# First stage of a two-layer inference step: the order of the first loads, and where the first two weight chunks are multiplied

## What was changed

The loads of the small vectors and constants move from SyncE's queue to ScalarE's, so that x and the conditioning tiles come first on SyncE's. Weight chunks 0 and 1 are loaded after the second and third conditioning tile, both ahead of the last one. `first_products` is no longer used in the first sub-layer. A new `start_products(slot, a, b)` multiplies one chunk for features a to b: both chunks for k = 0 to 3 between the conditioning products, and both for k = 4 to 7 after the last. `split_lo(0)` moves ahead of `first_copy(3)` and `split_lo(1)` behind `scaled(4..7)`, ahead of `first_copy(1)`; `split_hi(1)` moves ahead of xh 4 to 7.

```diff
@@ SyncE
-            (8 loads of vrow, load of cst)
             sp.dma_start(xin[:, 0, :], x_prompt[0]).then_inc(s_xin, 16)
...
-            for q in QUAD_ORDER:
-                if q == QUAD_ORDER[-1]:
-                    load_w1(0, 0, ffn_w1[0, 0], 0)
+            for o, q in enumerate(QUAD_ORDER):
                 for a in (0, 4):
                     sp.dma_start(first_ada[q][:, a:a + 4, :],
                                  src[:, a:a + 4, 512 * q:512 * q + 512]).then_inc(s_first[q], 16)
-            load_w1(1, 1, ffn_w1[0, 0], P)
+                if o in (1, 2):
+                    load_w1(o - 1, o - 1, ffn_w1[0, 0], (o - 1) * P)
@@ ScalarE
+            act.dma_start(cst[:, :], consts[:, 0:C_KEEP]).then_inc(s_cst, 16)
+            (8 loads of vrow)
             act.wait_ge(s_vt, 1)
...
                         if k:
                             split_hi(0, 0, 0, chunk_size(0))
+                            split_hi(1, 0, 1, chunk_size(1))
                         act.wait_ge(s_ada, 4 + k)
...
-                if m == 0:
-                    split_hi(1, 0, 1, chunk_size(1))
@@ VectorE
                     for k in range(4):
                         scaled(k)
                     first_bias(0)
+                    dve.wait_ge(s_ada, 4)
+                    for k in range(4):
+                        low(k)
+                    split_lo(0, 0, chunk_size(0))
                     first_copy(3)
                     first_bias(3)
                     dve.wait_ge(s_ada, 6)
...
                     for k in range(4, KT):
                         scaled(k)
-                    split_lo(0, 0, chunk_size(0))
+                    split_lo(1, 1, chunk_size(1))
                     first_copy(1)
-                    for k in range(4):
-                        low(k)
                     first_bias(1)
                     dve.wait_ge(s_ada, 8)
                     for k in range(4, KT):
                         low(k)
-                    split_lo(1, 1, chunk_size(1))
                     bounds()
@@ TensorE
+            def start_products(slot, a, b):
+
+                pe.wait_ge(s_lo, slot + 1)
+                for k in range(a, b):
+                    pe.wait_ge(s_xh, k + 1)
+                    for e in range(2):
+                        at_ = (e * KT + k) * P
+                        for i, w in enumerate((w_hi, w_lo)):
+                            nc.tensor.matmul(ps[2 * slot + e][:, 0:T], w[slot][:, at_:at_ + P], xh[:, k, :],
+                                             start=(k == 0 and i == 0), stop=False)
+                for k in range(a, b):
+                    pe.wait_ge(s_xl, k + 1)
+                    for e in range(2):
+                        at_ = (e * KT + k) * P
+                        last = nc.tensor.matmul(ps[2 * slot + e][:, 0:T], w_hi[slot][:, at_:at_ + P], xl[:, k, :],
+                                                start=False, stop=(k == KT - 1))
+                if b == KT:
+                    last.then_inc(s_used, 1)
...
-                first_products(s, [w1_weights(slot) for slot in range(2)])
+                if s:
+                    first_products(s, [w1_weights(slot) for slot in range(2)])
...
             first_turn(0)
+            start_products(0, 0, 4)
             first_sums(3)
             first_turn(3)
+            start_products(1, 0, 4)
             first_sums(1)
+            first_turn(1)
+            start_products(0, 4, KT)
+            start_products(1, 4, KT)
```

More of the change, by code:

```diff
@@ L435, in _ @@
         def _(sp):
[L436 to L445, removed]
             sp.dma_start(xin[:, 0, :], x_prompt[0]).then_inc(s_xin, 16)
@@ L627, in split_hi @@
                 nc.scalar.activation(w_hi[slot][:, 0:size], w_raw[slot][:, 0:size], ACT.Copy).then_inc(s_hi, 1)
+            flat = ada_b.rearrange("l (r q) -> (l r) q", q=P)
+            act.dma_start(cst[:, :], consts[:, 0:C_KEEP]).then_inc(s_cst, 16)
+            act.dma_start(vrow[:, 0, :], flat[0:P, :]).then_inc(s_vrow, 16)
+            act.dma_start(vrow[0:16, 1, :], flat[P:P + 16, :]).then_inc(s_vrow, 16)
+            act.dma_start(vrow[16:64, 1, :], norm_g.rearrange("l j (k q) -> (l j k) q", q=P)).then_inc(s_vrow, 16)
+            act.dma_start(vrow[64:72, 1, :], norm_f.rearrange("(k q) -> k q", q=P)).then_inc(s_vrow, 16)
+            act.dma_start(vrow[72:104, 1, :], hg_lb_logits.rearrange("l e (k q) -> (l e k) q", q=P)).then_inc(s_vrow, 16)
+            act.dma_start(vrow[104:105, 1, :], hg_norm_g).then_inc(s_vrow, 16)
+            act.dma_start(vrow[105:113, 1, :], c_ctx.rearrange("(k q) -> k q", q=P)).then_inc(s_vrow, 16)
+            act.dma_start(vrow[113:121, 1, :], c.rearrange("a (k q) -> (a k) q", q=P)).then_inc(s_vrow, 16)
             act.wait_ge(s_vt, 1)
@@ L1652, in first_products @@
                 for k in range(KT):
[L1653 to L1657, removed]
                     pe.wait_ge(s_xh, 8 * m + k + 1)
@@ L1661, in first_products @@
                             nc.tensor.matmul(outs[e], w, xh[:, k, :], start=(k == 0 and w is ws[0][e][0]), stop=False)
[L1662 to L1667, removed]
+                    if k == 0:
+                        pe.wait_ge(s_hi, n + 2)
+                    for e in range(2):
+                        nc.tensor.matmul(outs[2 + e], ws[1][2 * k + e][0], xh[:, k, :], start=(k == 0), stop=False)
+                for k in range(KT):
                     last = low(k)
@@ L1672, in first_products @@
                     for e in range(2):
-                        if m == 0:
-                            nc.tensor.matmul(outs[2 + e], ws[1][2 * k + e][0], xh[:, k, :], start=(k == 0), stop=False)
                         nc.tensor.matmul(outs[2 + e], ws[1][2 * k + e][1], xh[:, k, :], start=False, stop=False)
```

## The program it belongs to

```
def ada_params(cond, w, b):
    m = jax.nn.silu(cond) @ w + b              # cond: 2 vectors of 1024; w: 1024 x 9216
    return m.reshape(cond.shape[0], N_MOD, D_MODEL)

def modulated_norm(x, g, mod, j):
    return rms_norm(x, g) * (1 + scale) + shift   # scale, shift: rows 3j+1, 3j of mod

def half_ffn(x, mod, j, g, w1, w2):
    return x + 0.5 * gate_of(mod, j) * swiglu(modulated_norm(x, g, mod, j), w1, w2)

def swiglu(h, w1, w2):
    a, b = jnp.split(h @ w1, 2, axis=-1)       # w1: 1024 x 5632
    return (jax.nn.silu(a) * b) @ w2
```

## The kernel as it stood

| what | value |
|---|---|
| time before, median of 3 | 1667.59 us (1666.33 to 1670.86) |
| profiled execution, span | 1664.6 us |
| PE busy, whole span | 1612.3 us (97%) |
| x tiles issued (prompt, sample) | 4.40 and 4.88 us |
| first transpose of x, released by their landing | 12.26 us |
| conditioning product of tile 3 (16 matmuls) | 31.99 us, 1.93 us long |
| conditioning product of tile 0 (16 matmuls) | 26.55 us, 3.64 us long |
| copy of one conditioning result (`first_copy`) | 0.69 us |
| turn of one conditioning result (`first_turn`) | 1.05 us |

### One profiled run, no edit

How to read it: one execution, slowest core, us unless ns; L and a number is a source line. 1 busy time by engine, 2 the same in 40 slices (tenths; PEclk the granted TensorE clock), 3 DMA queues, 4 the chain that set the end, 5 groups by cost and what they waited for, 6 DMA issues and landing times.

```text
span 1664.6 us, 29429 instructions
## 1 busy us (share of the span) xinstructions
PE 1612.3 (97%) x11144; PEld 1560.8 (94%) x11144; DVE 1115.0 (67%) x1948; ACT 675.2 (41%) x907; POOL 144.9 (9%) x196
## 2 busy tenths in 40 slices
PE   5999999989999999999999999999999989999998
PEld 3999999978889999999999999989999889999998
DVE  4788876653547888866788887567677768734334
ACT  3444422434325434322543432256666534344222
POOL 0000000031010000000000000003122000000000
PEclk8999999999999999999999999999999999999999
DMA  9666655675334666555466655654332335544342
GB/s 314 177 189 177 189 160 170 196 204 188 122 103 143 195 184 188 166 167 170 127 191 185 184 162 173 179 174 144 104 102 84 109 102 148 155 127 126 109 134 73
DMA packets 349451, 261.87 MB, mean 157 GB/s; under 512 B 15305, under 2 KB 326978, under 8 KB 349378
## 3 DMA queue, kind: packets, MB, share of 16 engines
q1 hardware_dynamic: 326178, 191.09, 39.7%
q0 software_dynamic: 18432, 67.12, 12.1%
q10 hardware_dynamic: 4768, 2.62, 0.5%
HBM read 257.65 MB, written 3.15 MB: 157 GB/s over the span
## 4 chain that ended last, share of the span: by engine, by line
PE 88%; DVE 5%; ACT 2%; SPq 2%; DMA 1%; issue 1%; POOL 1%; DVEq 0%; POOLq 0%; ACTq 0%
PE bank L1528 25%; PE bank L1530 24%; PE bank L1529 24%; PE bank L1661 2%; PE bank L1546 1%; DVE w_lo L977 1%; PE bank L1676 1%; PE bank L1675 1%; PE bank L1558 1%; PE bank L1666 1%; SPq L499 1%; PE bank L1648 1%; ACT w_hi L627 1%; POOL bias L584 1%; DMA ada<-in_ada_w 1%
## 5 line engine op out<-in xcount | busy, mean ns | idle before, releaser
L977 DVE TENSOR_TENSOR w_lo<-w_raw,w_hi 128x2048 fp32r<-128x2048 f32 (+1 forms) x188 | 391.9, 2085 | 317.2 <-ACT w_hi L627 315.8
L1528 PE MATMUL bank<-xh,w_hi 128*128 128x384 f32 x1568 | 533.9, 340 | 4.6 <-DVE w_lo L977 3.4
L1530 PE MATMUL bank<-xh,w_lo 128*128 128x384 f32 x1568 | 525.1, 335 | 0.0
L1529 PE MATMUL bank<-xl,w_hi 128*128 128x384 f32 x1568 | 524.8, 335 | 0.0
L627 ACT ACTIVATE w_hi<-w_raw 128x2048 fp32r<-128x2048 f32 (+1 forms) x188 | 325.6, 1732 | 269.3 <-PE bank L1530 262.8
L1528 PEld LDWEIGHTS bank<-xh,w_hi 128*128 128x128 f32 x1568 | 294.6, 188 | 9.6 <-issue 7.1
L1529 PEld LDWEIGHTS bank<-xl,w_hi 128*128 128x128 f32 x1568 | 294.8, 188 | 0.4
L1530 PEld LDWEIGHTS bank<-xh,w_lo 128*128 128x128 f32 x1568 | 294.4, 188 | 0.0
L1000 DVE SCALAR_TENSOR_TENSOR acc<-ada,cond,acc 128x256 f32<-128x256 f32 x644 | 283.3, 481 | 9.8
L1528 PE MATMUL bank<-gg,w_hi 128*128 128x384 f32 x768 | 260.8, 340 | 0.0
L1530 PE MATMUL bank<-gg,w_lo 128*128 128x384 f32 x768 | 258.6, 337 | 0.0
(11 more groups left out here) (202 smaller groups left out, 1627.6 us busy)
## 6 DMA issues: line engine op xcount, KB each, us to landing
w_raw<-in_ffn_w SPq DMA_DIRECT2D x176, 512.0 KB, 4.9
ada<-in_ada_w POOLq DMA_DIRECT2D x128, 512.0 KB, 3.9
w_raw<-in_mix_w_in SPq DMA_DIRECT2D x56, 512.0 KB, 4.5
w_raw<-in_ffn_w SPq DMA_DIRECT2D x64, 384.0 KB, 3.7
w_raw<-in_ffn_w SPq DMA_DIRECT2D x64, 320.0 KB, 4.1
first_ada<-in_ada_w SPq DMA_DIRECT2D x8, 1024.0 KB, 12.8
w_raw<-in_mix_w_out SPq DMA_DIRECT2D x16, 512.0 KB, 4.5
bias<-in_na_rpb SPq DMA_DIRECT2D x16, 96.0 KB, 7.5
```

What stands on the lines that cost most here:

```text
L977: nc.vector.tensor_tensor(w_lo[slot][:, 0:size], w_raw[slot][:, 0:size], w_hi[slot][:, 0:size].bitcast(F32), ALU.subtract).then_inc(s_lo, 1)
L1528: nc.tensor.matmul(out, ah, bh, start=first, stop=False)
L1529: nc.tensor.matmul(out, ah, bl, start=False, stop=False)
L1530: return nc.tensor.matmul(out, al, bh, start=False, stop=last)
```

## Measured

Slower: a run takes 0.9% more time than it did.

The kernel became slower: 1684.32 us median (1682.14 to 1686.44) against 1666.96 us before (1665.41 to 1670.86), a ratio of 1.009 with a 95% interval of 1.0068 to 1.0112. The profiled execution has a span of 1684.8 us (1664.6 before), PE busy 1620.0 us (96%).

The account below looks back on a forecast made before the run. With TensorE busy 97% of the span, the steady loop's start was taken to decide: the alternating steps summed to 70 to 76 us instead of 61.1, 9 to 15 us later, never regained, giving 1679 us, range 1672 to 1686.

Parts of the forecast that it names:

- TensorE and VectorE alternate: Before the steady loop, half products and VectorE steps wait in turn; loop starts 9 to 15 us later; slower: chance 0.80.
- The loads decide nothing: Last conditioning tile still lands near 37.5 us, 1 MB more weights ahead using up its earlier start; no longer decides.
- The early gain: At the start, x tiles issued 3.5 us earlier; xh of features 0 to 3 starts near 30.5 instead of 33.99 us.
- The clock: Ahead of the loop: first 24 matmuls about 7 us at half clock, next 24 4 to 7, last 48 8.4 us.
- the steps from the copy of tile 1 to xh: Behind the product of tile 1: copy, turn, bias and xh of feature 4, 2.7 us, ahead of the last 48 matmuls.
- a faster outcome: Alternation hidden behind loads, both half chunks done at 37.5 us, loop start near 50.5 us, 1657 us; chance of faster 0.08.

## Review

### Why the prediction was right, and where its sum was too small

**The main cause.** The half products were put ahead of the conditioning products in TensorE's in-order stream, and each of them waits for VectorE. TensorE stood still for 8.85 us, multiplied half of chunk 0, and only then came to the product of conditioning tile 3; VectorE needed that product before it went on to the low part of chunk 1, while TensorE stood still for 5.40 us again; and the product of the last conditioning tile, which had landed at 37.91 us, started at 61.96 us behind the second half product. The steady loop started at 78.26 us instead of 61.09. With the new loads and the halved products kept, and only the conditioning products of tiles 3 and 1 (with the VectorE steps that belong to them) put ahead of the half products, the loop started at 62.03 us and the kernel took 1670.61 us, against 1684.32 us with the change and 1668.03 us before (ratio 1.001, 0.9995 to 1.0026). With tile 3 alone put ahead it was 66.78 us and 1672.62 us. So at the start of the loop tile 3 behind the first half product costs 11.5 us, and tile 1 behind the second 4.75 us; in the medians it is 11.7 and 2.0 us, and the second step is within the scatter. Each step moved instructions on TensorE and on VectorE together, so how much either engine's order costs alone stays open.

**Slower, because TensorE and VectorE alternate: right.** The prediction named this order as what decides, and its sequence of steps is the one of the chain. Products, copies, turns and scalings took about as long as foreseen (1.9, 0.7, 1.07 and 2.7 us), and nothing later gave the loss back: 17.17 us at the start of the loop, 17.36 us in the medians.

**The loads decide nothing: right.** The prediction had the last tile land at about 37.5 us, since its earlier start is used up by 1 MB of weights more ahead of it; it landed at 37.91 us. The new loads with the old order of products took 1669.37 us (ratio to before 1.0011, 0.9999 to 1.0022), with the loop at 61.05 us.

**The early gain: mis-sized.** The prediction let the normed x of features 0 to 3 follow the x tiles 3.5 us earlier, from 33.99 to 30.5 us. It came at 32.46 us, 1.5 us earlier. What was overlooked: on TensorE the transposes of the small vectors stand ahead of those of x. Moved to ScalarE's queue, and sharing the DMA engines with the x and conditioning tiles, the last vector load was issued at 5.15 us and landed 5.2 us later; before, the last load that these transposes wait for was issued at 4.00 us and they started at 6.59 us. So the first transpose of x went from 12.26 to 10.93 us only, though the later x tile, issued at 1.34 us, had landed 7.3 us later, at about 8.6 us:

```profile
xin<-in_x_sample SPq DMA_DIRECT2D x1, 1024.0 KB, 7.3
```

The Trainium skill, "DMA: Bandwidth & Descriptors", section "Queues, rings and completion order", says that ScalarE's and SyncE's queues use the same DMA engines, which take packets from them in turn; this trace agrees as far as it goes, with both queues active up to 10.4 us and the longer landing; it does not show single packets taking turns.

**The clock: right in kind, too small for the last group.** The prediction gave the first group of 24 matmuls about 7 us, the second 4 to 7, and the last 48 the 8.4 us of full clock. They took 6.25, 6.95 and 10.15 us, with a granted clock of 0.67, 0.59 and 0.85 over those stretches, each behind an idle or thinly used stretch. 96 matmuls at full clock take 16.8 us (8.60 us for 49), so the lower clock costs 6.5 us in all, more than a third of the loss, though the kernel before also paid some (its last conditioning product took 3.64 us instead of 1.9). It follows from the idling where this was tried: with TensorE kept busy by unused matmuls in its second idle stretch, the group behind it took 4.4 instead of 6.95 us. The other two groups still ran at 0.57 and 0.85 in that run, and its loop start was still 14.2 us later than before. The Trainium skill, "TensorE: Matmul & The Clock Gate", Part 1, calls the half clock the default state, which activity releases; the 0.58 of the idle stretch ahead of the second group and the 1.00 with the stretch filled agree with that.

**Not in the sum: the step into the loop.** With both chunks halved, chunk 0 is finished only one half product ahead of the loop, not a whole chunk (8.6 us) as before, and the low part of chunk 2 does not fit into it. TensorE waits 1.1 us there, in the changed kernel and in both kernels with conditioning products put ahead.

Summed up: the terms of the prediction add up to a loop start between 70.9 and 73.9 us, by whether the second group takes 4 or 7 us; the 76 us that it gave as the upper end has no term for its last 2 us. From 73.9 us, the first half product was 1.8 us later (37.7 foreseen, 39.51 measured), the first group 0.7 us shorter, the steps from the copy of tile 1 to xh 0.4 us longer (2.7 foreseen, 3.06 measured), the last 48 matmuls 1.7 us longer, and the step into the loop added 1.1 us; that gives the 78.26 us measured. So the loop start lay 2.3 us above the 70 to 76 us foreseen. The time, 1684.32 us against 1679, still fell inside the stated 1672 to 1686 us because that range is wider than 9 to 15 us of delay give (1677 to 1683 us).

**Where the gain went that a faster outcome would have had.** It needs both half chunks multiplied by the time when the last tile lands. But the normed x of features 0 to 3 comes at 32.46 us, and the high and low parts of chunk 0 take until 39.46 us: the first half product can't start before the last tile is there. The idle time that it was to fill ends where it could begin.

### What to carry to other kernels

Work that is moved into an engine's idle time is worth something only if its inputs are ready inside that time; read from the rows when the last input comes, not when the idle time starts. In an in-order stream it also takes everything behind it along: put products that other engines wait for first, and filling work behind them. And when a chain goes back and forth between two engines, count each crossing: here two more of them, with the idle time and the lower clock that came with them, put the loop 16 us later, and the profile shows them as two engines that are busy in turn.

### What the runs showed of the hardware

The small vectors, 8 loads of 0.5 to 64 KB, landed 5.2 us after the last issue on ScalarE's queue while 1 MB tiles ran on SyncE's; before, at the head of SyncE's queue with the x tiles issued behind them, TensorE could use them and the constants 2.6 us after their last issue. And filling an idle stretch only in part kept nothing of the clock: with 5.4 us of filling and 3.5 us of idle time behind it, the next 24 matmuls took 7.2 us at a granted clock of 0.57, against 6.25 us at 0.67 without filling.
